# The input projection of the second embedding layer, moved from its own block into the routing block of the mixture of experts

**Profile.** How to read it: one execution, slowest core, us unless ns; L and a number is a source line. 1 busy time by engine, 2 the same in 40 slices (tenths; PEclk the granted TensorE clock), 3 DMA queues, 4 the chain that set the end, 5 groups by cost and what they waited for, 6 DMA issues and landing times. The chain is left out here.

```text
span 2290.3 us, 35732 instructions
## 1 busy us (share of the span) xinstructions
PE 2060.7 (90%) x14944; PEld 1817.6 (79%) x14944; DVE 640.5 (28%) x1117; ACT 337.8 (15%) x650; POOL 123.2 (5%) x142
## 2 busy tenths in 40 slices
PE   6988996889999999899997669499999999999686
PEld 5866992678888888777885448389999999999665
DVE  5277656320000000227215861310110011100133
ACT  2552221000000000112211110111100111001021
POOL 0001214100000000000002000100000000000100
PEclk9998998899999999999997669689999999999888
DMA  8111001112222222222221100287778777787510
GB/s 324 65 56 53 4 4 42 48 63 77 80 73 73 93 72 72 73 72 85 70 77 62 56 21 19 75 287 238 261 244 285 261 243 258 242 287 259 197 33 38
DMA packets 70976, 282.89 MB, mean 124 GB/s; under 512 B 7952, under 2 KB 9104, under 8 KB 69600
## 3 DMA queue, kind: packets, MB, share of 16 engines
q1 hardware_dynamic: 63680, 255.43, 32.9%
q0 software_dynamic: 5040, 19.02, 2.2%
q10 hardware_dynamic: 2160, 7.03, 0.9%
HBM read 255.36 MB, written 26.10 MB: 123 GB/s over the span
## 5 line engine op out<-in xcount | busy, mean ns | idle before, releaser
L189 PE MATMUL ps<-normed,ring 128*128 128x260 f32 x3264 | 724.4, 384 | 0.0
L189 PEld LDWEIGHTS ps<-normed,ring 128*128 128x128 f32 x3264 | 622.4, 191 | 97.9 <-issue 2.8
L2305 PE MATMUL ps<-proj,ring 128*128 128x144 f32 x3168 | 392.3, 287 | 5.4 <-issue 4.9
L2305 PEld LDWEIGHTS ps<-proj,ring 128*128 128x128 f32 x3168 | 390.4, 191 | 7.8 <-issue 7.2
L2315 PE MATMUL ps<-wide,ring 128*128 128x144 f32 x1584 | 210.2, 292 | 0.0
L2315 PEld LDWEIGHTS ps<-wide,ring 128*128 128x128 f32 x1584 | 204.9, 196 | 1.1
L189 PE MATMUL ps<-proj,ring 128*128 128x260 f32 x640 | 151.7, 399 | 19.4 <-PEq L1039 8.4
L189 PEld LDWEIGHTS ps<-proj,ring 128*128 128x128 f32 x640 | 127.2, 200 | 41.6 <-issue 14.0
L189 PE MATMUL ps<-wide,ring 128*128 128x260 f32 x704 | 154.6, 383 | 0.9 <-DVE wide L1341 0.9
L189 PEld LDWEIGHTS ps<-wide,ring 128*128 128x128 f32 x704 | 133.8, 190 | 21.6 <-DVE wide L1341 1.3
L2381 DVE TENSOR_TENSOR wide<-temps,ps 128x144 f32<-128x144 f32 x99 | 30.1, 304 | 369.0 <-PE ps L2305 369.0
(11 more groups left out here) (445 smaller groups left out, 1890.2 us busy)
## 6 DMA issues: line engine op xcount, KB each, us to landing
ring<-in_w_moe_gu SPq DMA_DIRECT2D x198, 512.0 KB, 4.4
ring<-in_w_moe_dn SPq DMA_DIRECT2D x72, 704.0 KB, 5.8
ring<-in_w_gu SPq DMA_DIRECT2D x44, 512.0 KB, 3.4
ring<-in_w_in_cd SPq DMA_DIRECT2D x25, 512.0 KB, 3.6
ring<-in_w_in_ab SPq DMA_DIRECT2D x22, 512.0 KB, 3.5
ring<-in_w_dn SPq DMA_DIRECT2D x16, 704.0 KB, 4.1
ring<-in_w_ple SPq DMA_DIRECT2D x16, 640.0 KB, 4.0
slots_hbm<-wide POOLq DMA_DIRECT2D x1, 9216.0 KB, 30.1
```

Source lines behind the costliest of these rows:

```text
L189: mm = pe.matmul(dst[0:width, a:a + HALF], slab[:, k * width:(k + 1) * width], x[:, a:a + HALF], start=first and k == 0, stop=last and k = ...
L2305: mm = pe.matmul(hid_psum(m, s), slot(Q_MOE + 2 * m + s)[:, f * P:(f + 1) * P], XG(f), start=f == 0, stop=f == KD - 1)
```

**Timings so far.**

- median of 3 runs: 2290.73 us (2287.18 to 2292.0)
- span of the profiled execution, first to last instruction: 2290.3 us
- busy share of PE, PEld, DVE, ACT, POOL: 90%, 79%, 28%, 15%, 5%
- mean granted TensorE clock, as a share of full: 0.933
- start of the routing block's first PE work: 1435.73 us
- first instruction of the MoE block: 1488.44 us
- first combine matmul after the gathers: 2162.70 us
- norm product of the second embedding block: 2191.55 us
- norm product of the last norm: 2272.83 us

**Computes.**

```
for i in range(2):
    h = h + mixer_i(rmsnorm(h))
    h = h + (swiglu(rmsnorm(h)) if i == 0 else moe_swiglu(rmsnorm(h)))       # MoE: 8 experts, top 2
    gate = sigmoid(rmsnorm(h, norm_ple[i]) @ w_ple_gate[i])                  # 1024 x 1024
    h = h + gate * (p[i] @ w_ple_proj[i])                                    # 256 x 1024
y = rmsnorm(h, norm_final)
```

**Patch.**

`p[1] @ w_ple_proj[1]` is computed in the routing block in place of the embedding block.

- The projection weights of layer 1 are taken out of the embedding slabs (now 1024 columns, 512 KB) and packed into two slabs of 1024 columns (`w_pp1`, four tiles each). SP loads them at the end of `out_block`.
- POOL loads `p[1]` first thing in the routing block, into `temps` (`emb1`). TMPH, the MoE block's buffer there, lies behind it.
- After its last position matmul, PE does the eight projections, in three PSUM buffers in turn, waiting from the fourth on for the copy of the tile three before. ACT, after its last copy of tokens, copies each from PSUM to `wide` (`projected(m)`), where nothing else is written until the embedding block.
- In the embedding block of layer 1 POOL's load, PE's wait for it and the eight projections are gone, and DVE multiplies with `projected(m)`.

```diff
-Q_MOE = Q_OUT1 + KD
+Q_PP = Q_OUT1 + KD
+Q_MOE = Q_PP + 2
...
+        emb1 = C[:, 0:2 * T].rearrange("p (k t) -> p k t", t=T)
+        projected = lambda m: B[:, 7200 + m * T:7200 + (m + 1) * T]
...
-                    emb_in.on(pool.dma_start(emb, i["p"][layer]), 16)
+                    if not ahead:
+                        emb_in.on(pool.dma_start(emb, i["p"][layer]), 16)
...
                     norm_pe(pe)
-                    pe.wait_ge(emb_in.sem, emb_in.at(16))
-                    for m in range(2):
-                        wait_slab(pe, q0 + m)
-                        project(m)
+                    if not ahead:
+                        pe.wait_ge(emb_in.sem, emb_in.at(16))
+                        for m in range(2):
+                            wait_slab(pe, q0 + m)
+                            project(m)
                     for m in range(KD):
                         wait_slab(pe, q0 + m)
                         if m >= 2:
                             pe.wait_ge(evac.sem, evac.at(m - 1))
-                            project(m)
+                            if not ahead:
+                                project(m)
...
-                        S(dve.tensor_tensor(tmp2(m), tmp2(m), pt(2 * (m % 2) + 1), ALU.mult))
+                        S(dve.tensor_tensor(tmp2(m), tmp2(m), projected(m) if ahead else pt(2 * (m % 2) + 1), ALU.mult))
...
-        out_block(Q_OUT1, "w_out_cd", lambda k: xa(k)[:, 0:T] if k < 4 else vt(k - 4), None)
+        out_block(Q_OUT1, "w_out_cd", lambda k: xa(k)[:, 0:T] if k < 4 else vt(k - 4), "w_pp1", 2)
...
                 ek_mm.on(mm)
+                pe.wait_ge(emb_in.sem, emb_in.at(16))
+                for m in range(KD):
+                    wait_slab(pe, Q_PP + m // 4)
+                    if m >= 3:
+                        pe.wait_ge(pp_cp.sem, pp_cp.at(m - 2))
+                    mm = product(pe, pt(1 + m % 3), slot(Q_PP + m // 4)[:, 2 * P * (m % 4):2 * P * (m % 4 + 1)], 2,
+                                 lambda k: emb1[:, k, :])
+                    (slab_used if m % 4 == 3 else pp_mm).on(mm)
...
                     u_cp.on(act.activation(U_TOK(tt)[0:w, :], ps[2 + tt % 2][0:w, :], ACT.Copy))
+                for m in range(KD):
...
+                    pp_cp.on(act.activation(projected(m), pt(1 + m % 3), ACT.Copy))
...
             def _(pool):
+                emb_in.on(pool.dma_start(emb1, i["p"][1]), 16)
                 pool.wait_ge(pos_ready.sem, pos_ready.at(1))
...
-        ple_block(Q_PLE1, 1, None, "norm_ple1")
+        ple_block(Q_PLE1, 1, None, "norm_ple1", ahead=True)
```

More of the change, by code:

```diff
@@ L1207, in prefetch, with out_block @@
                 load_slab(sp, q0 + q, slab_rows(name, q))
-        def out_block(q0, name, rhs, nxt):
+        def out_block(q0, name, rhs, nxt, count=RING):
             with nc.Block() as block:
@@ L1215, in _ @@
                         load_slab(sp, q0 + m, slab_rows(name, m))
-                    if nxt:
-                        prefetch(sp, q0 + KD, nxt)
+                    prefetch(sp, q0 + KD, nxt, count)
                 @block.tensor
@@ L1363, in ffn_block, with ple_block @@
             end_of_block()
-        def ple_block(q0, layer, nxt, gain):
+        emb1 = C[:, 0:2 * T].rearrange("p (k t) -> p k t", t=T)
+        projected = lambda m: B[:, 7200 + m * T:7200 + (m + 1) * T]
+        def ple_block(q0, layer, nxt, gain, ahead=False):
             emb = A[:, 0:2 * T].rearrange("p (k t) -> p k t", t=T)
@@ L2088, in build_program @@
         PICKED = lambda n, tt: U_TOK(tt) if n == 0 else B[:, 1600 + 1024 * tt:1600 + 1024 * (tt + 1)]
-        TMPH = lambda m: C[:, SLOTS * (m % 2):SLOTS * (m % 2) + SLOTS]
+        TMPH = lambda m: C[:, 2 * T + SLOTS * (m % 2):2 * T + SLOTS * (m % 2) + SLOTS]
         row_t = lambda n: B[0:8, 2048 + n * T:2048 + (n + 1) * T]
@@ L2095, in build_program @@
              "end_mm", "end_ex", "wx", "s_mm", "s_up", "t_tr", "y_mm", "y_cp"))
+        pp_mm, pp_cp = signal("pp_mm"), signal("pp_cp")
         yr_cp, sent, picked = signal("rest_cp"), signal("sent"), [signal(f"picked{tt}") for tt in range(NT)]
@@ L2147, in _ @@
                     u_cp.on(act.activation(U_TOK(tt)[0:w, :], ps[2 + tt % 2][0:w, :], ACT.Copy))
+                for m in range(KD):
+                    if m % 4 == 3:
+                        act.wait_ge(slab_used.sem, Q_PP + m // 4 + 1)
+                    else:
+                        act.wait_ge(pp_mm.sem, pp_mm.at(m + 1 - m // 4))
+                    pp_cp.on(act.activation(projected(m), pt(1 + m % 3), ACT.Copy))
             @block.vector
@@ L2549, in pack @@
     a["w_dn"] = slabs(x["ffn_w_down"][0]).reshape(KD * P, 2, SLAB).reshape(KD, P, 2, SLAB).transpose(0, 2, 1, 3).reshape(-1, SLAB)
-    for l in range(2):
-        a[f"w_ple{l}"] = flat(np.concatenate([slabs(x["w_ple_gate"][l]), slabs(x["w_ple_proj"][l])], 2))
+    a["w_ple0"] = flat(np.concatenate([slabs(x["w_ple_gate"][0]), slabs(x["w_ple_proj"][0])], 2))
+    a["w_ple1"] = flat(slabs(x["w_ple_gate"][1]))
+    a["w_pp1"] = slabs(x["w_ple_proj"][1]).reshape(2, 4, P, 2 * P).transpose(0, 2, 1, 3).reshape(2 * P, 8 * P)
     a["p"] = np.stack([fm(np.concatenate([x["p_prompt"][l, 0], x["p_sample"][l, :, 0]], 0)) for l in range(2)])
```

**Predicted.** PE was taken to bound the embedding block, a scatter begun by POOL the routing block's end. The terms -10.5 - 3.1 - 1.3 + 0.5 sum to -14.4 us, giving 2276.3 us, range 2271 to 2282.

**Outcome.** The edit saved 0.62% of the run time.

The changed kernel takes 2275.55 us (median of 4 runs, 2274.32 to 2277.9) where the kernel before took 2291.07 us (4 runs, 2287.18 to 2292.0) beside it: a ratio of 0.9938, 95% interval 0.9924 to 0.9952. In a second set of runs it was 2276.14 against 2289.66 us, 0.9936 (0.9922 to 0.9949). The forecast was 2276.3 us.

A forecast was written before the change was run, and what follows sets the result against it.

The forecast's parts named there:

- Term 1: Embedding block: the projections of tiles 2 to 7 leave from between gate products, 1.75 us each, -10.5 us.
- The cover named for `evac`: Embedding block: PE waits for `evac` of the tile two before, with some 6 us of cover left.
- Term 2: Embedding block's start: without the first two projections, first normed tile to second gate product takes 9.6 us, not 12.74: -3.1 us.
- the two places that were used as a measure: Norms in the SwiGLU and the mixer with nothing in between: 9.16 and 10.08 us to the second product.
- The rival of the paying first product: Embedding block: first gate product runs wholly at the lower clock, +1.8 us in place of -3.1, 2281.2 us; chance 0.05.
- Term 3: After the last MoE block: four smaller slabs ahead of the first gathered pair let it arrive earlier, -1.3 us.
- Term 4: Routing block's end: projections use up the scatter's cover almost exactly, MoE block opens later, +0.5 us (0.1 to 0.9).
- the two sums: Routing block: the 64 projection records take 15.8 us if the clock rises after 3.6 us, 16.6 if after 5.3.
- One of the prediction's signs of being wrong: MoE block: prediction is wrong if the clock rises later than 9.3 us after the first transpose.
- the clock was up when the MoE block opened: Rival: MoE block starts at the full clock, gaining 2.3 us more, 2274.0 us; chance 0.08.
- the projections did not stay at the lower level: Rival denied here: routing block's projections stay at the lower clock, 28.0 us, MoE block 12.3 us late, 2288.1 us; chance 0.05.
- the last rival: MoE block held at the lower clock after PE loses its rest; 44 us there gives 2298 us; chance 0.04.

The follow-up runs named there:

- wide-slab run: Changed kernel with embedding slabs of 1280 columns as before, the 256 columns of projection weights loaded but not used: 2277.15 us, ratio 0.995 to the kernel before.
- held-back slabs: Changed kernel with SP's six embedding slabs held back until the last gather has landed: 2272.58 us, ratio 0.9927 to the kernel before.
- two tiles ahead: Changed kernel, but the embedding block uses only the projections of tiles 0 and 1 and computes the six others itself, slabs of 1280 columns: 2289.53 us, one execution.
- the load by SP: Changed kernel with the routing block's load of `p[1]` issued by SP instead of POOL, on its own semaphore: 2277.02 us, ratio 0.9943 to the kernel before.
- busy PE: Changed kernel with 20 records of an unused product at the start of PE's MoE block, ahead of its wait for fetched rows: 2273.05 us, ratio 0.993.
- the fastest version: Changed kernel with `p[1]` loaded by SP and the six embedding slabs held back until the last gather has landed: 2271.64 us, ratio 0.9922.

**Why the prediction was right.**

**Term 1, -10.5 us.** Right to the tenth: from the first sigmoid to the last norm's product 63.47 us became 52.96. The cover named for `evac` was there, and reading the projection from SBUF cost nothing (7.01 us a tile).

**Term 2, -3.1 us.** The second gate product begins 9.83 us after the first normed tile where 9.6 was taken, so -2.9. The first gate product ran at the lower level for its first half, as at the two places that were used as a measure. The rival of the paying first product was right that the product pays for the clock; it pays for some 4.7 us (2194.03 to about 2198.8), not to its end.

**Term 3, -1.3 us.** This step failed. Its mechanism was half right: slabs and gathers take turns, and smaller slabs land 2.6 us apart rather than 2.9. But the step took the gathers' start as given, and the slabs ahead of the first pair as fixed at four (by its own rows the fourth landed at 2163.0, just after the pair). ACT's longer list delays the gathers by 1.05 us, and in the changed kernel five slabs are through before the pair. With the copies on DVE, where the delay is gone, the fourth landed after the pair again (16.0 and 15.1 us after the store), and the pair was as early as forecast; at the norm's product nothing of it was left. The wide-slab run, where the gathers are late as well, gives 0.4 us there. Together the stage came out +0.8 us at the first combine matmul and +0.2 behind it, where -1.3 was forecast. That both runs with held-back slabs gained over 4 us at that matmul shows that the queue ahead of the gathers was the right place to look; the order of slabs and gathers moves more there than the slabs' size.

**Term 4, +0.5 us.** Right in kind, a little too dear: +0.1. The clock rose some 3 us after the projections' start, so they took 15.7 us, the lower of the two sums. In all nine profiles of kernels with single projections that ACT copies, the first copy began 3.44 to 3.47 us after PE's first projection; with doubled ones it was 5.21 us. The scatter decides the opening as before, 4.58 us after its last issue (4.49 and 4.40 before), with 0.6 us of cover left.

**What no term had.** The MoE block itself, from its first fetch to its last store, took 1.3 us less. It lost 2.1 us at its start and gained 3.4 later. The loss at the start goes with two things, a later landing and a later clock. The fetch of the 16 remaining rows landed after 4.3 us in place of 3.3, with one transfer of instructions in the stretch, of which the trace before has none:

```profile
q1 hardware_dynamic: 503, 1.81, 52.4%
q8 instruction: 1, 0.02, 0.5%
```

Over all fourteen profiles the place of that transfer goes with the delay. Where it lies 0.5 to 1.5 us behind the first fetch (both of the changed kernel, wide slabs, two tiles ahead, held-back slabs, the load by SP), PE's first transpose comes 4.67 to 4.81 us after it; where there is none in the stretch, or it lies earlier, 3.72 to 3.82 (busy PE aside, where the added records last until 4.5 us). Where it lies 4 to 5 us ahead of the fetch, beside the last scatter (busy PE, copies on DVE, the fastest version), the block opens 5.2 to 5.8 us after that scatter's issue, not 4.4 to 4.6 (doubled projections aside, which end the block themselves). It was not moved on purpose, so this is a correlation; which engine's list it belongs to stays open. The larger part goes with the clock. In three of the runs with the late landing (two tiles ahead, held-back slabs, the load by SP) it rose 13.0 to 13.1 us after the first fetch, as before, and DVE's first product came at 15.8 us. This is the load by SP, whose first fetch is at 1486.82:

```profile
1498.00:1500.00 2.00, 2.00 (x10) 2.00 (x10) 0.00 (x0) 0.00 (x0) 0.00 (x0) 0.52 0.84 344
1500.00:1502.00 2.00, 2.00 (x19) 2.00 (x18) 0.00 (x0) 1.24 (x1) 0.00 (x0) 1.00 0.13 29
```

In the changed kernel and with wide slabs it rose at 16.4, and the product came at 17.5. Why it rose later there is not shown. One of the prediction's signs of being wrong is met by this: the clock rose 11.6 us after the first transpose, where the sign's limit was 9.3. The gain behind the start is in the clock too: the ninth block's end, before and after, in windows with columns as in the earlier trace rows:

```profile
2134.00:2136.00 2.00, 2.00 (x11) 1.31 (x10) 0.00 (x0) 0.92 (x2) 0.00 (x0) 1.00 0.00 0
2136.00:2138.00 2.00, 2.00 (x9) 1.78 (x10) 0.00 (x0) 1.13 (x3) 0.00 (x0) 0.59 0.00 0
2138.00:2140.00 2.00, 2.00 (x11) 2.00 (x11) 0.00 (x0) 0.00 (x0) 0.00 (x0) 0.55 0.00 0
```

```profile
2134.00:2136.00 2.00, 2.00 (x16) 1.83 (x17) 0.00 (x0) 1.13 (x3) 0.00 (x0) 1.00 0.00 0
2136.00:2138.00 2.00, 2.00 (x18) 1.98 (x18) 0.31 (x1) 0.00 (x0) 0.00 (x0) 1.00 0.00 0
```

Before, the clock fell behind the transposes of the next rows (0.59, 0.55) with PE busy throughout; after, it did not. Such a fall costs 1.65 us: blocks are 70.8 or 72.5 us apart, of the eight such distances four were long before and three after, and the ninth block's end adds one before. Two falls fewer are the 3.3 us. All fourteen profiles agree: from DVE's first product to the last store it is 641.7 to 642.1 us with five such falls, 640.3 with four and 638.6 to 638.7 with three. What decides on a fall is not shown: held-back slabs and the load by SP start alike (15.80 and 15.83 us to DVE's first product) and have four and five. The sum of start and rest stayed between 656.1 and 657.8 us over the fourteen profiles and goes both ways among kernels with the change, so nothing of the change's gain should be put there.

So terms 1 and 2, which are 13.6 of the 14.4 us, were right for the reasons given, but that the total was right within a microsecond is luck, because two errors cancelled: 2.3 us of gain too much at the gathers, 1.7 us too little at the MoE block and the opening. The rivals failed: the clock was up when the MoE block opened but had fallen by its first transpose, the first gate product did not pay to its end, the projections did not stay at the lower level, and in the MoE block the clock rose only 3.3 us later after the first fetch (16.4 us, not 13.1), far from the 38 us at the lower level of the last rival.

**What to carry to other kernels.**

Work that depends on no result belongs where an engine waits for a transfer that nothing shortens, and its price there is read from how far its last instruction ends ahead of that wait's end: here 0.6 us, and the 14.0 us of doubled projections lengthened the routing block by 13.4. What an edit costs at a place where the same engine does the same thing elsewhere in the trace (a norm followed by a product) is best read from there: the two such places gave 9.2 and 10.1 us, and 9.8 was measured. Before counting on smaller transfers ahead of an urgent one, try the order: holding six slabs back moved the first gathered pair by 4.1 to 4.4 us. Cutting them by a fifth moved it by nothing while the gathers came late, by 1.3 to 1.7 us in the one run where they did not, and there too nothing was left at the next stage.

**What the runs showed of the hardware that was not expected.**

- The clock can fall behind PE's transposes though PE does not pause. In the kernel before PE was busy for 2.00 of 2.00 us in the three windows from 2134 to 2140, and the granted clock went from 1.00 to 0.59 and 0.55 around the transposes' end. It need not: behind the same transposes in the changed kernel's ninth block it stayed at 1.00. It fell behind five of nine such groups before and three after, at some 1.65 us each.
- One transfer of instructions (0.02 MB) beside a fetch of 64 KB goes with a landing 1.0 us later (4.3 against 3.3 us).
- Eight more instructions on ACT, in a block long past, delay what ACT releases at the MoE block's end by 1.1 us (6.75 against 5.64 us in the kernel before, 6.69 against 5.64 in the changed one); the cause is open.
- Slabs and gathers on two queues take turns, one slab to one gather: the slabs land 2.9 us apart with 640 KB and 2.6 with 512 KB, while gathers of 512 KB go through between them.
